# A depthwise convolution moved from GpSimd to VectorE, between the steps of a query chain

**Profiler page.** How to read it: one execution, slowest core, us unless ns; L and a number is a source line. 1 busy time by engine, 2 the same in 40 slices (tenths; PEclk the granted TensorE clock), 3 DMA queues, 4 the chain that set the end, 5 groups by cost and what they waited for, 6 DMA issues and landing times.

```text
span 507.2 us, 7722 instructions; the slowest of 8 cores (496.3 to 507.2 us)
## 1 busy us (share of the span) xinstructions
PE 469.1 (92%) x3214; PEld 336.1 (66%) x3214; DVE 270.7 (53%) x450; ACT 172.9 (34%) x282; POOL 52.0 (10%) x59
## 2 busy tenths in 40 slices
PE   0999999999999999999999989999699897899974
PEld 0766779999999999999999964343364444233311
DVE  2334697767778679875886541349926322100001
ACT  4435675634443344433333330312327102201000
POOL 4021000000000000000112120039810000000000
PEclk9999998888989889888888899989799999899999
DMA  8999998995987969999599989999999999999994
GB/s 202 342 337 346 346 341 258 297 311 150 314 295 224 273 204 291 302 329 273 145 295 334 328 246 319 337 341 335 349 341 318 339 290 327 348 342 350 347 334 122
DMA packets 23633, 151.13 MB, mean 298 GB/s; under 512 B 3773, under 2 KB 4318, under 8 KB 7214
## 3 DMA queue, kind: packets, MB, share of 16 engines
q1 hardware_dynamic: 22584, 147.79, 90.4%
q0 software_dynamic: 512, 2.36, 1.5%
q10 hardware_dynamic: 502, 0.49, 0.5%
HBM read 150.33 MB, written 0.42 MB: 297 GB/s over the span
## 4 chain that ended last, share of the span: by engine, by line
PE 81%; DMA 9%; DVE 7%; ACT 2%; issue 1%; DVEq 0%; ACTq 0%
PE PS L1291 17%; PE PS L1292 16%; PE PS L1293 16%; PE PS L1428 13%; DMA ring<-in_ffn_out 6%; PE PS L1316 4%; PE PS L1418 2%; DMA kv<-in_cache_kv,index 2%; PE PS L1643 1%; PE PS L1415 1%; PE PS L1552 1%; PE PS L1479 1%; PE PS L1504 1%; PE PS L1528 1%; DVE hss L1081 1%; PE PS L1589 1%
## 5 line engine op out<-in xcount | busy, mean ns | idle before, releaser
L1291 PE MATMUL PS<-uH,wH 128*128 128x258 f32 x352 | 105.2, 299 | 0.0
L1292 PE MATMUL PS<-uL,wH 128*128 128x258 f32 x352 | 103.8, 295 | 0.0
L1293 PE MATMUL PS<-uH,wL 128*128 128x258 f32 x352 | 103.5, 294 | 0.0
L1291 PEld LDWEIGHTS PS<-uH,wH 128*128 128x128 f32 x352 | 72.3, 205 | 5.6 <-issue 5.3
L1293 PEld LDWEIGHTS PS<-uH,wL 128*128 128x128 f32 x352 | 72.6, 206 | 0.0
L1292 PEld LDWEIGHTS PS<-uL,wH 128*128 128x128 f32 x352 | 72.6, 206 | 0.0
L881 DVE SCALAR_TENSOR_TENSOR wL<-ring,crow 128x1024 fp32r<-128x1024 f32 x48 | 58.7, 1222 | 7.0 <-PE PS L1293 6.5
L1428 PE MATMUL PS<-ring,u 128*64 128x512 f32 (+1 forms) x232 | 54.1, 614 | 2.1 <-DVE u L1270 2.1
L1291 PE MATMUL PS<-aH,wH 128*128 128x258 f32 x176 | 53.1, 302 | 0.0
L1292 PE MATMUL PS<-aL,wH 128*128 128x258 f32 x176 | 52.8, 300 | 0.0
L1293 PE MATMUL PS<-aH,wL 128*128 128x258 f32 x176 | 52.8, 300 | 0.0
(11 more groups left out here) (334 smaller groups left out, 658.9 us busy)
## 6 DMA issues: line engine op xcount, KB each, us to landing
ring<-in_ada SPq DMA_DIRECT2D x17, 1024.0 KB, 13.3
ring<-in_ffn_out SPq DMA_DIRECT2D x15, 1024.0 KB, 23.3
ring<-in_ada_dve SPq DMA_DIRECT2D x12, 1024.0 KB, 9.5
ring<-in_ffn_in SPq DMA_DIRECT2D x11, 1024.0 KB, 9.6
ring<-in_gate SPq DMA_DIRECT2D x7, 1024.0 KB, 16.1
ring<-in_up SPq DMA_DIRECT2D x6, 1024.0 KB, 18.6
ring_spare<-in_ada SPq DMA_DIRECT2D x5, 1024.0 KB, 11.2
ring_aL<-in_ffn_in SPq DMA_DIRECT2D x4, 1024.0 KB, 18.4
```

The source lines that it names most:

```text
L1291: mm(dst, a[0], b[0], start=start, stop=False)
L1292: mm(dst, a[0], b[1], start=False, stop=False)
L1293: return mm(dst, a[1], b[0], start=False, stop=stop)
```

**Timings so far.**

- time, median of 3 runs: 507.77 us (lowest 507.67)
- profiled execution: 508.97 us, span 507.2 us
- PE busy: 469.1 us, 92%
- DVE busy: 270.7 us, 53%
- ACT busy: 172.9 us, 34%
- POOL busy: 52.0 us, 10%
- HBM read: 150.33 MB
- chain that ended last: PE 81%, DMA 9%, DVE 7%, ACT 2%

**Task.**

```python
u = rmsnorm(h) * (1 + scale_m) + shift_m
q_a, kv_a, k_pe, glu_in, gates = split(u @ w_in)
q = rmsnorm_head(rope(rmsnorm(q_a) @ w_uq))           # 16 heads of 64 + 32
k = rmsnorm_head(concat(kv_lat @ w_uk, k_rope))       # the same for the keys
z = glu_in_a * sigmoid(glu_in_b)
y = causal_depthwise_conv(z, w_dw) + b_dw             # 31 taps, 1024 channels
y = silu(layernorm(y) * g_cn + b_cn)                  # mean and variance over the channels
B = y @ w_conv_out
A = attention(q, k, latent cache) @ w_attn_out
h = h + gate * ((sigmoid(g_a) * A + sigmoid(g_b) * B) @ w_out)
y_out = h + 0.5 * gate2 * swiglu_2(...)               # weights from HBM
```

**Patch.** VectorE convolves all eight tiles, in an order that places tiles between the steps of the query chain. GpSimd loses its five tiles, the bias and both sums over the tiles; the sums become one reduction each on VectorE. The root and reciprocal of the own key become a second, later pair; the queries' squares and the own key's squares now go to the tile `sig` instead of `junk`.

```diff
@@ GpSimd
-            def taps_summed(t, dst):
-                n = CW
-                while n > 2:
-                    half = n // 2
-                    own.wait()
-                    own.done(g.tensor_tensor(t[..., 0:half], t[..., 0:half], t[..., n - half:n], ALU.add))
-                    n -= half
-                own.wait()
-                own.done(g.tensor_tensor(dst, t[..., 0], t[..., 1], ALU.add))
-
-            def tiles_summed(t):
-
-                own.wait()
-                own.done(g.tensor_tensor(ysum[:, :, :], t[:, 0:4, :], t[:, 4:8, :], ALU.add))
-                own.wait()
-                own.done(g.tensor_tensor(ysum[:, 0:2, :], ysum[:, 0:2, :], ysum[:, 2:4, :], ALU.add))
-                own.wait()
-                g.tensor_tensor(ysum[:, 0, :], ysum[:, 0, :], ysum[:, 1, :], ALU.add).then_inc(ysum_done, 1)
-
-            pool.wait_ge(zbuf_done, 1)
-            for kt in range(0, POOL_TILES, 2):
-                n = min(2, POOL_TILES - kt)
-                own.wait()
-                own.done(g.tensor_tensor(ctmp[:, 0:n, :, :], *windows(kt, n), ALU.mult))
-                taps_summed(ctmp[:, 0:n, :, :], y[:, kt:kt + n, 0:OWN])
-            pool.wait_ge(conv_done, 1)
-            own.wait()
-            own.done(g.tensor_tensor(y[:, :, :], y[:, :, :], vec[:, V_BDW:V_BDW + KT].unsqueeze(2).to_broadcast([P, KT, ROWS]),
-                                     ALU.add))
-            tiles_summed(y)
-
+            pool.wait_ge(ysum_done, 1)
             g.memset(yT[:, :, :], 0.0).then_inc(pads, 1)
-            pool.wait_ge(ysq_done, 1)
-            pool.wait_ge(mean_ps, 1)
-            tiles_summed(ysq)
@@ ScalarE
-            for t in range(2):
-                act.wait_ge(k_ps, t + 1)
-                if t:
-                    act.wait_ge(tok_sum, 1)
-                b = (6, 0)[t]
-                f(junk[:, 0:D], PS[:, b:b + 2, :].rearrange("p a n -> p (a n)"), ACT.Square).then_inc(tok_sq, 1)
+            squares_q = sig[:, :, :].rearrange("p a n -> p (a n)")[:, 0:8 * QK]
+            act.wait_ge(k_ps, 1)
+            f(junk[:, 0:D], PS[:, 6:8, :].rearrange("p a n -> p (a n)"), ACT.Square).then_inc(tok_sq, 1)
+            act.wait_ge(tok_ready, 1)
+            f(squares_q, qtok[:, :, :].rearrange("p h d -> p (h d)"), ACT.Square).then_inc(tok_sq, 1)
+            act.wait_ge(tok_sum, 1)
+            act.wait_ge(k_ps, 2)
+            f(junk[:, 0:D], PS[:, 0:2, :].rearrange("p a n -> p (a n)"), ACT.Square).then_inc(tok_sq, 1)
             act.wait_ge(k_ps, 3)
             f(kown[:, :, 0:NOPE], PS[:, 4, :].rearrange("p (h d) -> p h d", d=NOPE), ACT.Copy).then_inc(k_sb, 1)
-            act.wait_ge(tok_sum, 2)
-            act.wait_ge(tok_ready, 1)
-            f(junk[:, 0:8 * QK], qtok[:, :, :].rearrange("p h d -> p (h d)"), ACT.Square)
-            f(junk[:, 8 * QK:16 * QK], kown[:, :, :].rearrange("p h d -> p (h d)"), ACT.Square).then_inc(tok_sq, 1)
             act.wait_ge(tok_sum, 3)
-            f(hss[:, :], hss[:, :], ACT.Sqrt, bias=epsc[:, :], scale=1.0 / QK).then_inc(tok_root, 1)
+            f(hss[:, 0:2 * H + 8], hss[:, 0:2 * H + 8], ACT.Sqrt, bias=epsc[:, :], scale=1.0 / QK).then_inc(tok_root, 1)
             act.wait_ge(rk_ready, 1)
             f(rkb[:, :, :], hrs[:, 0:2 * H].unsqueeze(2).to_broadcast([P, 2 * H, OWN]), ACT.Copy).then_inc(rkb_done, 1)
+            act.wait_ge(tok_ready, 2)
+            f(squares_q, kown[:, :, :].rearrange("p h d -> p (h d)"), ACT.Square).then_inc(tok_sq, 1)
+            act.wait_ge(tok_sum, 4)
+            f(hss[:, 2 * H + 8:3 * H], hss[:, 2 * H + 8:3 * H], ACT.Sqrt, bias=epsc[:, :], scale=1.0 / QK).then_inc(tok_root, 1)
@@ VectorE
             def key_sums(t):
-                dve.wait_ge(tok_sq, t + 1)
-                v.tensor_reduce(hss[:, H * t:H * t + H], junk[:, 0:D].rearrange("p (h d) -> p h d", h=H), AX_X, ALU.add
-                                ).then_inc(tok_sum, 1)
-                dve.wait_ge(tok_sum, t + 1)
-                own.done(v.tensor_scalar(hss[:, H * t:H * t + H], hss[:, H * t:H * t + H], kss[:, t:t + 1], None, ALU.add))
+                dve.wait_ge(tok_sq, (1, 3)[t])
+                own.done(v.tensor_reduce(hss[:, H * t:H * t + H], junk[:, 0:D].rearrange("p (h d) -> p h d", h=H), AX_X, ALU.add))
+                own.wait()
+                v.tensor_scalar(hss[:, H * t:H * t + H], hss[:, H * t:H * t + H], kss[:, t:t + 1], None, ALU.add).then_inc(tok_sum, 1)
+
+            def own_sums(n, c):
+                dve.wait_ge(tok_sq, n)
+                v.tensor_reduce(hss[:, c:c + 8], sig[:, :, :].rearrange("p a n -> p (a n)")[:, 0:8 * QK].rearrange("p (h d) -> p h d", h=8),
+                                AX_X, ALU.add).then_inc(tok_sum, 1)
...
-            convolve(5)
+            convolve(0)
             dve.wait_ge(krp_ps, 1)
             v.tensor_copy(krTp[:, :], PS[0:ROPE, 5, 0:SEQ]).then_inc(krp_sb, 1)
             dve.wait_ge(q_sb, 1)
             own.done(rotate(qtok[:, :, NOPE:QK], qtok[:, :, NOPE:QK], 2, 8))
-            convolve(6)
+            own.wait()
+            dve.sem_inc(tok_ready, 1)
+            convolve(1)
             key_sums(0)
+            own_sums(2, 2 * H)
+            own.done(v.tensor_tensor(qtok[:, :, :], qtok[:, :, :], gqk[:, :].unsqueeze(1).to_broadcast([P, 8, QK]), ALU.mult))
+            convolve(2)
+            convolve(3)
             key_sums(1)
             dve.wait_ge(k_sb, 1)
             own.done(v.tensor_copy(kown[:, :, NOPE:QK], krope[:, 0:1, :].to_broadcast([P, 8, ROPE])))
             own.wait()
             dve.sem_inc(tok_ready, 1)
-            cs = ctmp2[:, 1, 0:KT, :]
-            own.done(v.tensor_tensor(cs, stT[:, :, :], wdw, ALU.mult))
-            own.wait()
-            own.done(v.tensor_reduce(y[:, :, OWN:ROWS], cs.unsqueeze(2), AX_X, ALU.add))
-            dve.wait_ge(tok_sq, 3)
-            v.tensor_reduce(hss[:, 2 * H:3 * H], junk[:, :].rearrange("p (h d) -> p h d", h=H), AX_X, ALU.add
-                            ).then_inc(tok_sum, 1)
-            own.done(v.tensor_tensor(qtok[:, :, :], qtok[:, :, :], gqk[:, :].unsqueeze(1).to_broadcast([P, 8, QK]), ALU.mult))
             dve.wait_ge(tok_root, 1)
-            v.reciprocal(hrs[:, :], hss[:, :]).then_inc(rk_ready, 1)
+            v.reciprocal(hrs[:, 0:2 * H + 8], hss[:, 0:2 * H + 8]).then_inc(rk_ready, 1)
             dve.wait_ge(rk_ready, 1)
             own.wait()
             own.done(v.tensor_tensor(qn[:, :, :], qtok[:, :, 0:NOPE], hrs[:, 2 * H:2 * H + 8].unsqueeze(2).to_broadcast([P, 8, NOPE]),
                                      ALU.mult))
             v.tensor_tensor(qtok[:, :, NOPE:QK], qtok[:, :, NOPE:QK],
                             hrs[:, 2 * H:2 * H + 8].unsqueeze(2).to_broadcast([P, 8, ROPE]), ALU.mult).then_inc(q_done, 1)
-
+            cs = ctmp2[:, 1, 0:KT, :]
+            own.wait()
+            own.done(v.tensor_tensor(cs, stT[:, :, :], wdw, ALU.mult))
+            own.wait()
+            own.done(v.tensor_reduce(y[:, :, OWN:ROWS], cs.unsqueeze(2), AX_X, ALU.add))
+            own_sums(4, 2 * H + 8)
+            convolve(4)
+            convolve(5)
+            convolve(6)
             convolve(7)
             own.wait()
-            dve.sem_inc(conv_done, 1)
+            own.done(v.tensor_tensor(y[:, :, :], y[:, :, :], vec[:, V_BDW:V_BDW + KT].unsqueeze(2).to_broadcast([P, KT, ROWS]),
+                                     ALU.add))
+            own.wait()
+            v.tensor_reduce(ysum[:, 0, :], y[:, :, :].rearrange("p k r -> p r k"), AX_X, ALU.add).then_inc(ysum_done, 1)
...
             absorbed(0)
+            dve.wait_ge(ysq_done, 1)
+            v.tensor_reduce(ysum[:, 0, :], ysq[:, :, :].rearrange("p k r -> p r k"), AX_X, ALU.add).then_inc(ysum_done, 1)
             dve.wait_ge(q_done, 1)
...
+            dve.wait_ge(tok_root, 2)
+            own.done(v.reciprocal(hrs[:, 2 * H + 8:3 * H], hss[:, 2 * H + 8:3 * H]))
             own.wait()
             own.done(v.tensor_tensor(snew[:, :], snew[:, :], hrs[:, 2 * H + 8:3 * H], ALU.mult))
@@ TensorE
-            pe.wait_ge(tok_sq, 2)
+            pe.wait_ge(tok_sq, 3)
             pe.wait_ge(rkb_done, 1)
```

More of the change, by code:

```diff
@@ L48 @@
 ROWS = OWN + 1
-POOL_TILES = 5
 GROUP = P // OWN
@@ L314, in decoder_layer @@
         (yT,) = over(room["zbuf"], ("yT", [P, KT, M]))
-        ctmp, ctmp2 = over(room["X"], ("ctmp", [P, 2, OWN, CW]), ("ctmp2", [P, 2, OWN, CW]))
+        (ctmp2,) = over(room["X"], ("ctmp2", [P, 2, OWN, CW]))
         Sp, qabsT, olT, qrT, ysq = over(room["X"], ("Sp", [P, NG, SEQ]), ("qabsT", [P, 2, H, OWN]), ("olT", [P, 2, H, ROWS]),
```

**Forecast.** The prediction took the weight stream, not an engine, as the late bound; of 2.4 us kept by TensorE only about 1.0 us would reach the end: 507.8 - 1.0 = 506.8 us, within 504.5 to 509.0.

**Effect.** Slower: a run takes 2.1% more time than it did.

The changed kernel takes 518.8 us (median of 6 runs), the kernel before 507.7 us beside it. The ratio is 1.021, 95% interval 1.018 to 1.024: slower, where 506.8 us was forecast; whether by more or less than 2% the interval leaves open. Both sets hold executions in which the cores of one die show a lower granted clock and the time is longer; the ratio leaves these out, and the two profiled executions, before and after, are of that kind, with the longer cores on different dies.

What follows compares the result with a forecast made beforehand.

Steps and rivals of the forecast that it cites:

- GpSimd beside it makes VectorE's instructions long, and without it that time returns: VectorE's query chain and convolution: five more tiles cost 11.9 us, and about as much returns from long instructions once GpSimd idles.
- The key factors, which scale the keys and which TensorE needs first, come near 357 us and the 4.1 us wait ahead of them goes: Before L1504: with GpSimd idle and the own key out of the chain, factors near 357 us; TensorE's 4.10 us idle goes.
- The convolution's sum comes about 369.5 us, TensorE waits for it from 367.9 us and keeps 2.4 us of the 4.1: At L1522: sum ready near 369.5 us as before; TensorE arrives at 367.9 us, waits, and keeps 2.4 of 4.1 us.
- The 2.4 us won: At L1522: the part of TensorE's 4.1 us lead kept after waiting for the sum, releasing later ring slots sooner.
- The stream of weights bounds the end, so a shift of TensorE hardly shows: Late in the kernel: time follows weight bytes unless ring slots free too late; most of TensorE's gain becomes waiting for weights.
- the forecast 1.0 us: At the end: gain from the dry DMA stretch at 400 to 410 us, 0.8 us plus some from its slow edges.
- The way to a slower end named in the forecast: If GpSimd does not cause VectorE's long instructions: sum some 9 us late, queue dry, about 516 us; over 2% slower 0.03.

**Why the prediction was wrong.**

The main cause: TensorE's granted clock. The change moves a wait of TensorE, from ahead of the key factors to the matmul that makes the mean over the channels for the layer norm behind the convolution. There the clock falls from 2.4 to 1.2 GHz (1.00 to 0.50 in the rows), and on some cores it stays at half through the attention's products behind it, up to the first product with the normalised convolution (`yT`). In the profiled execution one core took 33.2 us from the mean to that product, another core 17.6 us for the same matmuls. The kernel ends with its slowest core. On one chip the changed kernel took 1.016 (1.011 to 1.022) of the kernel before, and with the wait filled by matmuls that serve nothing, VectorE untouched, 1.0006 (0.9985 to 1.0026). The filled wait lasted 2 us longer and the sum came no earlier, but the clock stayed at 1.00 there on all eight cores: all of the loss measured on that chip hangs on the clock.

Point by point:

- *GpSimd beside it makes VectorE's instructions long, and without it that time returns.* Right, as far as before and after show it. The multiply of 2.34 us became 0.28 us and a 16-column addition fell from 2.56 to 0.23 us, while the reductions over 1024 columns stayed at 1.21 and 1.22 us. The Trainium skill's GPSIMD Engine Reference (section Specifications) has the two engines share their SBUF interfaces, with contention for VectorE instructions in a 2-port perf mode or with two SBUF inputs. The multiplies, which read two tiles, agree: 2.34 to 0.28 us.
- *The key factors, which scale the keys and which TensorE needs first, come near 357 us and the 4.1 us wait ahead of them goes.* Right, with room: the slowest core had them at 354.9 us and did not wait there.
- *The convolution's sum comes about 369.5 us, TensorE waits for it from 367.9 us and keeps 2.4 us of the 4.1.* This step failed. The sum came at 367.4 us on the slowest core, earlier than forecast, but TensorE stood there for 2.5 to 4.3 us instead of 1.6, and for 5.2 us on all cores of another chip. Above all the forecast priced the wait at its own length and put the clock behind it at nothing. Between the mean and the first product with `yT` the halved clock cost the slowest core 15.6 us (33.2 against 17.6 on a core that kept the clock). The trace of before had the warning: on the core whose wait ahead of the key factors was 4.10 us, the sixteen matmuls behind it took 3.76 us, at a clock of 0.50; they take 2.05 us after the change. There the clock fell on four cores and was back within 7 us on all four, so the old wait did not show how long it can stay. (The 2.4 us won is 2.5 by the forecast's own times.)
- *The stream of weights bounds the end, so a shift of TensorE hardly shows.* Right for the gain: with the clock kept, the time is that of before within 0.3%, and even the forecast 1.0 us is not seen. (The forecast read a wait for weights before every slot of the last product; the trace of before has one, of 0.38 to 1.73 us, only before the last five of its groups of matmuls.) For the loss the stream hid only a part. On one core of one chip, with the wait empty against filled, the products of the last feed-forward layer began 12.2 us later. Ring slots came free so late that the DMA engines ran dry meanwhile (shares of 0.44, 0.76 and 0.75 in three stretches of 10 us, against 0.99 to 1.01), so the stream had no lead left to hide it all: some 4 us came back where TensorE waits for the last weights, and the core ended 7.9 us later.
- *The way to a slower end named in the forecast, VectorE's sum 9 us late.* It did not occur; that its 516 us lies near the measured 518.8 us is chance. With the sum delayed instead in the kernel before, to make a wait of 3.7 to 4.8 us at the same matmul, that kernel took 497.7 to 505.8 us in four runs against 493.75 us, with VectorE's old order.

On the slowest core the clock fell to 0.50 behind a wait of 4.13 us and stayed there through 33 us of matmuls without a pause. That a wait lowers the clock and work raises it is the rule of the Trainium skill's TensorE: Matmul & The Clock Gate (section Part 1: The HAM clock gate). The trace agrees on the fall; on the rise it agrees on the cores that came back within 7 us and not on this one, and the measurement decides. The same page of the Trainium skill has the moment of the rise vary from run to run. Here it varied from core to core, and widely: four cores with waits of 2.52 to 2.54 us were at half for over 30 us, for some 3.4 us, for some 3.4 us, and not at all.

What stays open is why one core recovers within 7 us and another stays at half for over 30 us, with the same matmuls behind the same wait. What follows the wait seems to bear on it. Behind the old wait ahead of the key factors come sixteen matmuls of 128 columns and then a strip of eight of 512 columns; with another edit, two such strips came right behind the mean. In the 20 falls of these kinds the clock was back within 7 us each time. Behind the mean's wait, with one strip or none before the narrow products, 7 of 23 falls lasted 30 us or more. But with the two strips the clock fell a second time among the narrow products and the kernel still took 1.015 of the kernel before, and no run separated the number, the width and the order of the matmuls from each other or from chance.

**What to carry to other kernels.**

When a change moves TensorE's wait, price the clock along with the wait: look in the trace for what the matmuls behind a wait of that length take now, and at which products would be caught by a halved clock. A wait in front of a long run of narrow products can cost more than its length (here 15.6 us on one core behind a wait of 4.1 us, and 7.9 us of the whole kernel's time behind one of 5.2 us), and on eight cores the unluckiest core sets the time. Judge such a change by the granted clock of every core in short stretches, since a busy share of 100% hides it.

**What the runs showed of the hardware that was not expected.**

- The clock stayed at 1.2 GHz for over 30 us while TensorE had no idle time at all: on the slowest core from 367.4 to 400.6 us. On it, and on the other long core of that execution and the two of the changed kernel's repeat on another chip, it rose as the narrow products ended and the strips of `yT` began.
- It fell without a long wait: with two strips put right behind the mean, a wait of 1.34 us between narrow products was followed by 17 to 20 us at half clock on all eight cores.
- Equal waits did not give equal clocks: of eight cores with the same 5.2 us wait, six came back after some 7 us and two after 34 us, and these two ended 6 us after the others.
- In the kernel before, two of VectorE's long instructions ended with the GpSimd instruction that was already running when they began, on the slowest core: the multiply of 2.34 us ended at 344.82 us, GpSimd's addition beside it at 344.67; the 16-column addition of 2.56 us ended at 353.15 us, GpSimd's multiply at 353.11. The second multiply, which took 0.28 us, began together with GpSimd's next addition and was not held up.
